# Vectors and two weight tiles loaded ahead of x, which comes in halves; in the scan, two small up-projections on different row halves and head sums spread by 128 columns at once

## The edit

- Start: `vec_t` is loaded first on SP's queue, then weight tiles 0 and 1, then x in two halves with a semaphore each, then tile 2. ACT loads its function table first, rounds tiles 0 and 1, then forms `hx_hi` half by half, then rounds tile 2; DVE follows the same order.
- `lora` of direction 0: decay's weights and inputs lie on partitions 0 to 63, those of the rate on 64 to 127 (columns of the input projection, `mu` and `a_up` are swapped by half on the host), and the matmuls of the two alternate.
- Head spread: a table `pick` (40 x 512, loaded by POOL) holds for each head its row of ones over 64 columns, so that one matmul spreads two heads to 128 columns.
- Constants: `ones` is one column, broadcast; the scan's mask is one mask for both directions (it is no longer reversed), so the table is smaller.

```diff
-            sp.dma_start(xT[:, :, :], x).then_inc(x_in, 16)
-            for s in range(RAW):
+            sp.dma_start(vec_t[:, :], vecs[0]).then_inc(vec_first, 16)
+            for s in range(2):
                 load(stream[s], s, s)
+            for i, cs in enumerate(X_PARTS):
+                sp.dma_start(xT[:, cs, :], x[:, cs, :]).then_inc(x_in[i], 16)
+            load(stream[2], 2, 2)
             sp.dma_start(cst[:, :], cst_in).then_inc(consts_in, 16)
...
-            pool.dma_start(vec_t[:, :], vecs[0]).then_inc(vec_in, 16)
...
+            pool.dma_start(pick[:, :], pick_in).then_inc(picks_in, 16)
...
+                    if n == HD:
+                        return TE.matmul(o, picked(at, heads), rn8[at:at + H, 0, :], start=True, stop=True)
...
-                def lora(d, col, two_banks):
+                def lora(d, cols, first_banks):
+
                     for c in range(RC):
-                        m = TE.matmul(bank[two_banks[c // 2]][:, (c % 2) * S:(c % 2 + 1) * S],
-                                      lo_w[HD * d:HD * d + HD, col, c * P:(c + 1) * P],
-                                      wag[HD * d:HD * d + HD, col, :], start=True, stop=True)
-                    m.then_inc(*ten.mark(("lora", d, col)))
+                        for col, b in zip(cols, first_banks):
+                            r = HD * (d ^ col)
+                            m = TE.matmul(bank[b[c // 2]][:, (c % 2) * S:(c % 2 + 1) * S],
+                                          lo_w[r:r + HD, col, c * P:(c + 1) * P],
+                                          wag[r:r + HD, col, :], start=True, stop=True)
+                            if c == RC - 1:
+                                m.then_inc(*ten.mark(("lora", d, col)))
...
-                        lora(0, 0, (0, 1))
-                        lora(0, 1, (2, 3))
+                        lora(0, (0, 1), ((0, 1), (2, 3)))
...
                         for j in range(RC):
-                            for e in range(2):
-                                m = TE.matmul(bank[j // 2][HD * e:HD * e + HD, (j % 2) * S:(j % 2 + 1) * S],
-                                              picked(2 * j + e, HD), rn_rw[0:H, 0, :], start=True, stop=True)
+                            m = TE.matmul(bank[j // 2][:, (j % 2) * S:(j % 2 + 1) * S],
+                                          picked(0, range(2 * j, 2 * j + 2)), rn_rw[0:H, 0, :], start=True, stop=True)
...
-            sc.wait_ge(x_in, 16)
-            sc.wait_ge(vec_in, 16)
-            for c in range(KC):
-                SE.mul(hx_hi[:, c, :], xT[:, c, :], vv("norm_ffn1", c)).then_inc(first_hi, 1)
-            for m in range(HL):
+            SE.preload_act_table(ACT.Sigmoid)
+            for m in range(2):
                 hi(m)
+            sc.wait_ge(vec_first, 16)
+            for arrived, cs in zip(x_in, X_PARTS):
+                sc.wait_ge(arrived, 16)
+                for c in range(cs.start, cs.stop):
+                    SE.mul(hx_hi[:, c, :], xT[:, c, :], vv("norm_ffn1", c)).then_inc(first_hi, 1)
+            hi(2)
```

More of the change, by code:

```diff
@@ L105 @@
 NC = 0
-for _name, _n in (("ident", P), ("ones", P), ("mean64", P), ("ident64", C), ("rot", P), ("es", RC * SUMS),
-                  ("er", 2 * SUMS), ("scan", 2 * S), ("freq", 1), ("eps", 4)):
+for _name, _n in (("ident", P), ("ones", 1), ("mean64", P), ("ident64", C), ("rot", P), ("es", RC * SUMS),
+                  ("er", 2 * SUMS), ("scan", S), ("freq", 1), ("eps", 4)):
     CST[_name] = NC
@@ L138, in constants @@
     put("ident", np.eye(P))
-    put("ones", np.ones((P, P)))
+    put("ones", np.ones((P, 1)))
     put("mean64", (i[:, None] // HD == i[None] // HD) / HD)
@@ L175, in constants @@
     masks = np.concatenate([v.reshape(P, -1) for v in (tm, m1, lev)], 1).astype(np.float32)
-    sc = np.ones((P, 2, S))
-    sc[:, 0, ::C] = 0
-    sc[:, 1, C - 1::C] = 0
+    sc = np.ones((P, S))
+    sc[:, ::C] = 0
     put("scan", sc)
+    pick = np.zeros((SUMS + H, RW), np.float32)
+    for hd in range(H):
+        for r in (hd, SUMS + hd):
+            pick[r, hd * HD:(hd + 1) * HD] = 1
     freq = 10000.0 ** (-np.arange(0, ROPE, 2) / ROPE)
@@ L184, in constants @@
     put("eps", np.tile(np.array([NORM_EPS, GN_EPS, LN_EPS, 0.0]), (P, 1)))
-    return c, masks
+    return c, masks, pick
 PIECES = KC
@@ L266, in counted, with program @@
         return self.now
-def program(nc, x, pos, stream, vecs, cst_in, msk_in, lora, wuq_in, wukv_in, out, known):
+def program(nc, x, pos, stream, vecs, cst_in, msk_in, pick_in, lora, wuq_in, wukv_in, out, known):
     ctx = ExitStack()
@@ L293, in program @@
         msk = sb("masks", [P, NM], BF)
+        pick = sb("pick", [SUMS + H, RW])
         cst = sb("consts", [P, NC])
@@ L408, in program, with ones, picked @@
         ident = cc("ident", P)
-        def picked(h, n):
-            return ident[0:H, h:h + 1].broadcast_to([H, n])
+        def ones(n, rows=P):
+            return cc("ones", 1, 0, rows).broadcast_to([rows, n])
+        def picked(a, heads):
+            return pick[a:a + H, heads.start * HD:heads.stop * HD]
         QUADS = range(2)
@@ L433, in program @@
         masks_in = sem("masks_in")
-        x_in = sem("x_in")
+        picks_in = sem("picks_in")
+        X_PARTS = (slice(0, KC // 2), slice(KC // 2, KC))
+        x_in = [sem(f"x_in{i}") for i in range(len(X_PARTS))]
         pos_in = sem("pos_in")
@@ L439, in program @@
         first_squares, first_sums = sem("first_squares"), sem("first_sums")
-        vec_in = sem("vec_in")
+        vec_in, vec_first = sem("vec_in"), sem("vec_first")
         lora_in = sem("lora_in")
@@ L557, in _ @@
             pool.wait_ge(masks_in, 16)
+            pool.wait_ge(picks_in, 16)
             pool.wait_ge(pos_in, 16)
-            pool.wait_ge(vec_in, DEPTH * 16)
+            pool.wait_ge(vec_in, (DEPTH - 1) * 16)
             pool.wait_ge(lora_in, DEPTH * 16)
@@ L609, in norm @@
                     for k in (0, KC - 1):
-                        m = TE.matmul(bank[NORM_BANK][:, 0:S], cc("ones", P), fsq[:, k, :], start=k == 0, stop=k > 0)
+                        m = TE.matmul(bank[NORM_BANK][:, 0:S], ones(P), fsq[:, k, :], start=k == 0, stop=k > 0)
                     m.then_inc(*ten.mark(f"norm {i}"))
@@ L727, in _ @@
                     for c in range(a, b):
-                        m = TE.matmul(bank[0][:, o:o + S], cc("ones", P), sq_lat[:, c, :], start=c == a, stop=c == b - 1)
+                        m = TE.matmul(bank[0][:, o:o + S], ones(P), sq_lat[:, c, :], start=c == a, stop=c == b - 1)
                 m.then_inc(*ten.mark("latent norms"))
@@ L765, in _ @@
                     TE.matmul(bank[0][0:SUMS, 0:S], cc("es", SUMS, j * SUMS), kn_sq[:, j, :], start=j == 0, stop=False)
-                TE.matmul(bank[0][0:SUMS, 0:S], cc("ones", SUMS, 0, ROPE), kr_sq[0:ROPE, :], start=False, stop=True)
+                TE.matmul(bank[0][0:SUMS, 0:S], ones(SUMS, ROPE), kr_sq[0:ROPE, :], start=False, stop=True)
                 pe.wait_ge(*act.at("q squares"))
@@ L781, in spread @@
                     return m
+                pe.wait_ge(picks_in, 16)
                 pe.wait_ge(*vec.at("inverse"))
@@ L794, in _ @@
                 for j in range(PAIRS):
-                    m = spread(bank[4 + j // 2][:, (j % 2) * S:(j % 2 + 1) * S], 0, HD, (2 * j, 2 * j + 1))
+                    m = spread(bank[4 + j // 2][:, (j % 2) * S:(j % 2 + 1) * S], 0, HD, range(2 * j, 2 * j + 2))
                     if j % 2:
@@ L799, in _ @@
                 for j in range(PAIRS):
-                    m = spread(bank[2 - 2 * (j // 2)][:, (j % 2) * S:(j % 2 + 1) * S], SUMS, HD, (2 * j, 2 * j + 1))
+                    m = spread(bank[2 - 2 * (j // 2)][:, (j % 2) * S:(j % 2 + 1) * S], SUMS, HD, range(2 * j, 2 * j + 2))
                     if j % 2:
@@ L1040, in _ @@
                     if d == 0:
-                        lora(1, 0, (2, 5))
+                        lora(1, (0,), ((2, 5),))
                     else:
@@ L1055, in _ @@
                         pe.wait_ge(*act.at(("sw", 1)))
-                        lora(1, 1, (2, 5))
+                        lora(1, (1,), ((2, 5),))
                         pe.wait_ge(*vec.at(("conv", *CONV_TAPS[-1][::-1])))
                         for c in range(RC):
-                            m = TE.matmul(bank[4][:, 0:S], cc("ones", P), cvo[:, c, :], start=c == 0, stop=c == RC - 1)
+                            m = TE.matmul(bank[4][:, 0:S], ones(P), cvo[:, c, :], start=c == 0, stop=c == RC - 1)
                         m.then_inc(*ten.mark("cv mean"))
@@ L1088, in _ @@
                         for c in range(RC):
-                            m = TE.matmul(bank[4][:, 0:S], cc("ones", P), cv_sq[:, c, :], start=c == 0, stop=c == RC - 1)
+                            m = TE.matmul(bank[4][:, 0:S], ones(P), cv_sq[:, c, :], start=c == 0, stop=c == RC - 1)
                         m.then_inc(*ten.mark("cv var"))
@@ L1112, in _ @@
                 for j in range(RC):
-                    for e in range(2):
```

(43 more changed lines are left out.)

## What the kernel has to compute

```python
for i in range(DEPTH):                                   # DEPTH = 2
    x = x + 0.5 * swiglu(rms_norm(x, norm_ffn1[i]), ffn1_w1[i], ffn1_w3[i], ffn1_w2[i])
    h = rms_norm(x, norm_mix[i])
    p_rw, p_cv, p_mla, p_gate = jnp.split(h @ w_in[i], splits, axis=-1)
    y_rw, v_first = rwkv7_branch(p_rw, h, ...)
    ...
    x = x + merged @ w_o[i]
    x = x + 0.5 * swiglu(rms_norm(x, norm_ffn2[i]), ...)

def rwkv7_branch(...):
    p = centred_shift_mix(p, mu)
    r, k, v, wd, ad, gd = jnp.split(p, ...)              # wd, ad: two directions x 64 columns
    wd = jnp.tanh(wd.reshape(B, S, 2, 64))
    w_log = -softplus(-(w0 + einsum('bsdr,drc->bsdc', wd, w_up))) - 0.5
    decay = exp(-exp(w_log))
    icl = sigmoid(a0 + einsum('bsdr,drc->bsdc', ad, a_up))
    kk = (k * k_k) / max(norm of each of 8 heads of 64, 1e-12)
    ...
    o = layer_norm(scan, per head of 64) ...
```

## Baseline

| | before |
|---|---|
| time, median of 3 (lowest to highest) | 1613.24 us (1610.85 to 1620.34) |
| profiled execution, its own time | 1617.59 us |
| its span | 1615.8 us |
| PE busy | 1546.5 us (96%) |
| DVE busy | 1174.7 us (73%) |
| ACT busy | 760.8 us (47%) |
| POOL busy | 90.1 us (6%) |
| chain that ended last, by engine | PE 79%, DVE 12%, ACT 4%, issue 3%, DMA 2% |
| mean granted TensorE clock | 0.988 |

### Its profile

The page is one execution under the profiler, slowest core; times in us unless marked ns, Lnnn a source line. Parts: engine busy times, 40 slices in busy tenths (PEclk is TensorE's granted clock), DMA queues, the critical chain, the costliest instruction groups (busy, mean ns, idle before and its releaser), DMA issues.

```text
span 1615.8 us, 40178 instructions
## 1 busy us (share of the span) xinstructions
PE 1546.5 (96%) x17083; PEld 1436.9 (89%) x17083; DVE 1174.7 (73%) x1739; ACT 760.8 (47%) x1169; POOL 90.1 (6%) x103
## 2 busy tenths in 40 slices
PE   5999999998998999999999999999989989999999
PEld 5999897877888899999899999878888888999998
DVE  4777778988786677777667766989795866777764
ACT  5444565564161355544444444655712513554442
POOL 1000120000030001000100000200000300000000
PEclk9999999999999999999999999999997999999999
DMA  5755642232021355555566555323310212555554
GB/s 183 276 185 177 192 155 81 92 116 93 17 67 42 100 163 177 195 183 188 187 203 230 183 184 181 131 79 118 110 50 16 80 43 92 178 187 184 184 185 153
DMA packets 61940, 227.92 MB, mean 141 GB/s; under 512 B 6896, under 2 KB 7920, under 8 KB 60880
## 3 DMA queue, kind: packets, MB, share of 16 engines
q1 hardware_dynamic: 60624, 218.26, 41.5%
q0 software_dynamic: 1152, 7.21, 1.2%
HBM read 224.69 MB, written 1.05 MB: 140 GB/s over the span
## 4 chain that ended last, share of the span: by engine, by line
PE 79%; DVE 12%; ACT 4%; issue 3%; DMA 2%; ACTq 0%; SPq 0%; DVEq 0%; POOLq 0%
PE banks L569 16%; PE banks L570 15%; PE banks L571 15%; PE banks L635 10%; PE banks L636 5%; DVE wlo L1519 3%; PE banks L981 2%; DMA raw<-in_stream 2%; ACT whi L1141 1%; DVE arena L1997 1%; PE banks L862 1%; DVE cvx L1767 1%; PE banks L993 1%; PE banks L991 1%; PE banks L747 1%
## 5 line engine op out<-in xcount | busy, mean ns | idle before, releaser
L1519 DVE TENSOR_TENSOR wlo<-raw,whi 128x1024 fp32r<-128x1024 f32 x411 | 506.4, 1235 | 284.9 <-ACT whi L1141 283.4
L1141 ACT CAST whi<-raw 128x1024 fp32r<-128x1024 f32 x411 | 429.3, 1048 | 464.5 <-PE banks L571 315.8
L569 PE MATMUL banks<-hx,whi 128*128 128x256 f32 x1696 | 486.4, 287 | 21.5 <-DVE wlo L1519 17.6
L570 PE MATMUL banks<-hx,whi 128*128 128x256 f32 x1696 | 480.9, 284 | 0.0
L571 PE MATMUL banks<-hx,wlo 128*128 128x256 f32 x1696 | 480.8, 283 | 0.0
L569 PEld LDWEIGHTS banks<-hx,whi 128*128 128x128 f32 x1696 | 326.3, 192 | 28.4 <-DVE wlo L1519 17.9
L570 PEld LDWEIGHTS banks<-hx,whi 128*128 128x128 f32 x1696 | 326.4, 192 | 0.2
L571 PEld LDWEIGHTS banks<-hx,wlo 128*128 128x128 f32 x1696 | 326.4, 192 | 0.0
L635 PE MATMUL banks<-gg,whi 128*128 128x512 f32 x704 | 244.3, 390 | 0.0
L569 PE MATMUL banks<-h,whi 128*128 128x256 f32 x760 | 229.5, 302 | 4.4 <-DVE h L1663 3.0
L570 PE MATMUL banks<-h,whi 128*128 128x256 f32 x760 | 217.8, 287 | 0.0
(11 more groups left out here) (298 smaller groups left out, 1898.7 us busy)
## 6 DMA issues: line engine op xcount, KB each, us to landing
raw<-in_stream SPq DMA_DIRECT2D x411, 512.0 KB, 3.5
arena<-in_wuq POOLq DMA_DIRECT2D x2, 1152.0 KB, 12.3
lo_w<-in_lora POOLq DMA_DIRECT2D x2, 1024.0 KB, 8.1
arena<-in_wukv POOLq DMA_DIRECT2D x2, 1024.0 KB, 15.4
xT<-in_x SPq DMA_DIRECT2D x1, 1024.0 KB, 4.8
out<-xT SPq DMA_DIRECT2D x8, 128.0 KB, 3.4
consts<-in_cst SPq DMA_DIRECT2D x1, 642.5 KB, 8.5
masks<-in_msk POOLq DMA_DIRECT2D x1, 288.0 KB, 3.9
```

The costliest lines, as they stand in the source:

```text
L569: TE.matmul(o, wh, hi, start=first, stop=False, **kw)
L570: TE.matmul(o, wh, lo, start=False, stop=False, **kw)
L1141: SE.copy(whi[:, m % HL, :], raw[:, m % RAW, :]).then_inc(hi_ready, 1)
L1519: TT(wlo[:, m % HL, :], raw[:, m % RAW, :], whi[:, m % HL, :].bitcast(F), ALU.subtract)\
```

## Expected

The prediction took PE, busy for 96% of the span, as the bound. From 1613.2 us it took 7 for the start and 2.4 for the projections, giving 1603.8; it predicted 1604 us, with 8 chances in 10 for 1600 to 1609.

## Measured

Change in run time: -0.57%.

| | before | after |
|---|---|---|
| first measurement, median of 6 executions | 1613.7 us (1610.85 to 1620.34) | 1602.89 us (1600.03 to 1607.27) |
| all executions of this study | 1611.55 us, median of 99 | 1604.46 us, median of 18 |
| profiled execution, span | 1615.8 us | 1605.5 us |
| mean granted clock, all executions | 0.9924 | 0.9926 |

The first measurement gives a ratio of 0.9943 (95% interval 0.9925 to 0.9960). A second one, of 12 executions, gave 0.9958 (0.9940 to 0.9977).

A forecast was written before the change was run, and what follows sets the result against it.

The forecast's parts named there:

- the two carriers: Earlier first product on PE, 7 us (5.5 to 8), and overlapping projections in two layers, 2.4 us in all.
- the landing of x: At the kernel's start: first half of x in at 7.1 us, second at 8.4, PE beginning near 8.1.
- the work behind shifts along: After the first product: later work moves earlier with it, 7 us gained, 5.5 to 8 allowing for a slower queue.
- only PE's filling moves forward: Scan's projections: overlap saves 1.8 us a layer, but DVE's scan waits for ACT, so 1.2 us a layer counts.
- The spreads: Scan's joined head spreads: gain nothing, as a pair costs 0.49 us and a full-width matmul 0.46.
- The base: Whole kernel: 1613.2 us for before, from which the predicted gains were subtracted.
- The way to a slower end: Projections not overlapping, dearer spreads and late tiles outweighing the start: about 1618 us; slower by over 0.5% had chance 0.03.
- the bound of 0.5%: Whole kernel: faster by over 0.5% had chance 0.66; within 0.5%, 0.31; slower by over 0.5%, 0.03.

## Review

### Why the prediction came out right, and where its terms were off

**The main cause.** The change is faster because PE's first product comes earlier and the projections take less of PE's time: 7.5 us in all, of which the start brings 4.1 us (plus or minus 0.5), the projections on two row halves 2.6 (0.5), and the spreads with their constants 0.9 (0.5). These come from one fit to 189 executions of eight kernels, in which each part was present or left out; each execution's mean granted clock is in the fit. It lets the parts add up, which start and projections do not quite do (see Open). Taken out of the full change, the start costs 4.7 us, the projections 2.6, the spreads 0.4; put into the kernel before alone, they give 2.8, 2.0 and 0.7 us (each about plus or minus 1, all at equal clock, that is on a straight line of time against mean clock, read at 0.994). The prediction had the two carriers right and their order: 7 us for the start, 2.4 for the projections, 0 for the spreads.

**The start was sized too high: 7 us forecast, 4.1 measured.** The step that failed is the landing of x, which the change loads in two halves behind the vectors and two weight tiles. The prediction took the queue's rate of before, 390 GB/s, for the new order and put the first half of x at 7.1 us and PE's first product at 8.1. (It let the queue run from 2.7 us on; the 291 GB/s over the first 8 us that it worked from would give 2.0 at that rate, and so a still earlier landing.) Five profiled executions had the new start: two of the kernel after, and one each of the start alone, of after without the projections and of after without the spreads. In them that half landed at 9.8, 8.4, 8.4, 8.7 and 8.6 us and PE began at 11.17, 9.78, 9.78, 10.07 and 9.98, where five executions with the old start began at 15.17 to 15.63. So the first profiled execution of the kernel after is the latest of its kind. From 4 to 6 and from 6 to 8 us the queue moved 315 and 262 GB/s in that one, 346 to 369 and 270 to 295 in the other four, and 388 to 412 and 409 to 417 with the old order. Why it is slower was not isolated. Two smaller things add to it. The prediction had both tiles rounded by the time x lands; DVE formed the low part of the second until 8.3 to 8.9 us, so a half that landed at 7.1 would have had to wait. And from the landing to the first product 1.4 us passed, not 0.9.

The second part of the step, "the work behind shifts along", held in part. The first product came 5.3 us earlier on average of five executions against five; at the rounding of the 16th weight tile, behind two waits for weight tiles in the first feed-forward block, 3.0 us were left (58.2 against 61.2 us on average), or 3.5 without the two executions that ran some 3 us at the lower clock between 36 and 41 us. In the two executions first profiled those two waits took 0.4 and 0.5 us longer after the change; over all ten their ranges overlap.

**What in the start pays.** The late vectors headed the chain, landing at 7.5 us with a 1.28 us table load behind them. Moving only them to the head of the queue and loading the table early brought the first product to 13.59 us, a gain of 2.0 us. With two tiles rounded while x is on its way, and x in halves, the first product comes another 2.4 to 3.8 us earlier. In time, at equal clock, the vectors and the table alone gave 2.3 us and the start alone 2.8, each plus or minus 0.9, so what the new order of tiles and x adds to the time itself is not resolved by these two. The Trainium skill, ScalarE: Activation LUTs, What ACT_TABLE_LOAD costs, has about 1283 ns for the load itself. The trace agrees: 1.28 us, and it leaves the chain when it is issued before the waits.

**The projections were sized right: 2.4 us forecast, 2.6 measured.** They take 2.00 us in place of 3.72 in each layer. The forecast counted 1.2 us a layer, on the ground that only PE's filling moves forward and that ACT and DVE behind the first projection gain nothing. The sum is near: 1.4 us in layer 0 and 0.8 in layer 1 were still there at PE's transposes behind them. The ground held for DVE's scan, which still waits for ACT (3.46 us, 3.40 before), and not for ACT: in layer 0 a wait of 1.02 us for a product of PE is gone, and ACT's next exponentials start 5.60 us earlier where the projections start 4.19 earlier. So the match of the sum hides one layer sized too low and one too high.

**The spreads were right as far as rows go.** The four full-width spreads take 1.99 us where the eight half-width ones took 1.94. The 0.9 us of the fit are in no row that was found; left out of the full change they cost 0.4 us, within the interval.

**The base and the clock.** The forecast of 1604 us stands on 1613.2 us, the median of three executions; 99 executions have 1611.55. It takes off 9.4 us where the work gives 7.5. The two errors cancel to 0.2 us of the sum, and that is luck: 1611.55 - 7.5 = 1604.05, and 18 executions of after have a median of 1604.46. The first measurement's 10.8 us between the medians are too much by chance: its six executions of after had a mean clock of 0.9942, the next twelve 0.9918, and 0.0024 is worth 3.0 us by the line (the two medians, 1602.89 and 1604.77, differ by 1.9). Against before the two lots were faster by 0.57% and 0.42%, so that the bound of 0.5%, which the chance of 0.66 was given for, lies between them.

**The way to a slower end** that the prediction named (projections that do not overlap, full-width spreads that cost more than their pairs, later tiles that arrive late) did not come. The projections overlapped and the spreads cost nothing; of its parts only the late tiles showed: some 2 us of the 5.3 that the start gave at the first product were gone behind the two waits for weight tiles.

**Open.** Start and projections together give 7.2 us at equal clock and 2.8 + 2.0 = 4.8 alone, a difference of 2.3 us (plus or minus 1.5) with no row to it. It may be one of reading: seven of the twelve executions of the start alone had a clock of 0.990 or less, and with a line of its own in place of the common slope it gives 4.2 us (plus or minus 1.3), which would leave some 1 us. And whether the change makes the 17 us at the lower clock in layer 1's scan rarer is not settled. Three of the six profiled executions without the whole new start had that stretch, none of the five with it. The mean clock can't stand in for it, as one of these five had 0.990 without it; at 0.990 or less were 2 of 18 executions of after against 28 of 99 of before.

### What to carry to other kernels

Find what heads the chain at the start of a kernel, and let the engines prepare what is already there (weight tiles, function tables) while the last-needed input is on its way; but price the new queue below the rate of the old one (262 to 295 GB/s from 6 to 8 us here, where the old order had 409 to 417). Matmuls of 64 rows on two row halves, alternating and into different banks, cost here little more than one half alone (2.00 us, against 3.72 for both in turn); two of 64 columns that already ran side by side gained nothing from being joined (1.99 us against 1.94). Where the time of one program swings by 1%, read each execution's granted clock with its time before a part is credited: here the part that pays most showed no gain in its own median.

### What the runs showed of the hardware that was not expected

With PE 96% busy, one and the same program still lies between 1604.8 and 1625.7 us, and the granted clock explains most of it (0.997 to 0.983, 1.25 us for 0.001). The longest stretch at the lower level, 17 us, comes at one place, layer 1's scan, in some executions and not in others: three of the eleven profiled executions had it. In the one of the kernel before, PE had been working through small matmuls with pauses, 8.44 us busy in the 10 us window ahead of the fall.

The landing of one 512 KB half of x, behind the same transfers, differed by 1.4 us between executions (8.4 to 9.8 us in five). Busy DMA engines did not move the same amount in both orders: a share of 0.86 to 0.88 of them went with 315 and 262 GB/s there, and a share of 0.96 to 1.01 with 395 and 412 before. With the start alone it was 1.01 and 0.93 with 367 and 289.
